# Head norms of the two mixers in the second block: squares summed as two rounded parts, and a later place for the sums

**Profile.** The page is one execution under the profiler, slowest core; times in us unless marked ns, Lnnn a source line. Parts: engine busy times, 40 slices in busy tenths (PEclk is TensorE's granted clock), DMA queues, the critical chain, the costliest instruction groups (busy, mean ns, idle before and its releaser), DMA issues.

```text
span 1252.0 us, 26315 instructions
## 1 busy us (share of the span) xinstructions
PE 1235.3 (99%) x10099; PEld 1181.9 (94%) x10099; DVE 871.1 (70%) x1690; ACT 683.2 (55%) x1329; POOL 140.6 (11%) x142
## 2 busy tenths in 40 slices
PE   7999999999999999999999999999999999999999
PEld 6888999999996789999999889999999899999998
DVE  5888777777666877777677867665664767766543
ACT  5666455554465655555446766554345765555432
POOL 0000400001200031000463004000220002200000
PEclk9999999999999999999999999999999999999999
DMA  8323355534542134454556335555554334554551
GB/s 318 136 102 106 130 172 183 183 126 164 211 147 102 69 116 181 175 177 150 183 218 249 133 122 182 177 193 188 183 186 152 136 104 146 190 194 177 202 172 64
DMA packets 31567, 203.46 MB, mean 163 GB/s; under 512 B 3616, under 2 KB 4640, under 8 KB 10864
## 3 DMA queue, kind: packets, MB, share of 16 engines
q1 hardware_dynamic: 30096, 197.83, 43.9%
q0 software_dynamic: 800, 3.21, 0.7%
q10 hardware_dynamic: 576, 1.11, 0.3%
HBM read 201.09 MB, written 1.05 MB: 161 GB/s over the span
## 4 chain that ended last, share of the span: by engine, by line
PE 92%; DVE 4%; ACT 1%; POOL 1%; issue 1%; DMA 0%; SPq 0%; POOLq 0%; DVEq 0%
PE ps L711 26%; PE ps L712 26%; PE ps L713 26%; DVE w_lo L1782 1%; PE ps L1084 1%; PE ps L1062 1%; PE ps L1116 1%; PE ps L804 1%; PE ps L1101 1%; PE ps L806 1%; PE ps L805 1%; POOL acc L2419 1%; PE ps L926 1%; PE ps L930 1%; POOL sq L2417 1%
## 5 line engine op out<-in xcount | busy, mean ns | idle before, releaser
L1782 DVE TENSOR_TENSOR w_lo<-raw,w_hi 128x1024 fp32r<-128x1024 f32 (+2 forms) x394 | 464.3, 1211 | 95.0 <-ACT w_hi L1306 94.3
L1306 ACT ACTIVATE w_hi<-raw 128x1024 fp32r<-128x1024 f32 (+2 forms) x394 | 379.2, 1002 | 188.9 <-PE ps L713 185.2
L711 PE MATMUL ps<-x_hi,w_hi 128*128 128x256 f32 (+2 forms) x1384 | 399.7, 289 | 9.1 <-DVE w_lo L1782 9.1
L712 PE MATMUL ps<-x_lo,w_hi 128*128 128x256 f32 (+2 forms) x1384 | 393.1, 284 | 0.0
L713 PE MATMUL ps<-x_hi,w_lo 128*128 128x256 f32 (+2 forms) x1384 | 392.5, 284 | 0.0
L711 PEld LDWEIGHTS ps<-x_hi,w_hi 128*128 128x128 f32 x1384 | 261.5, 189 | 13.8 <-issue 12.6
L712 PEld LDWEIGHTS ps<-x_lo,w_hi 128*128 128x128 f32 x1384 | 261.2, 189 | 0.7
L713 PEld LDWEIGHTS ps<-x_hi,w_lo 128*128 128x128 f32 x1384 | 261.3, 189 | 0.0
L711 PE MATMUL ps<-X_x_hi,w_hi 128*128 128x256 f32 (+2 forms) x568 | 162.5, 286 | 0.2 <-DVE X_x_lo L2255 0.2
L712 PE MATMUL ps<-X_x_lo,w_hi 128*128 128x256 f32 (+2 forms) x568 | 161.2, 284 | 0.0
L713 PE MATMUL ps<-X_x_hi,w_lo 128*128 128x256 f32 (+2 forms) x568 | 160.4, 282 | 0.0
(11 more groups left out here) (310 smaller groups left out, 1785.4 us busy)
## 6 DMA issues: line engine op xcount, KB each, us to landing
raw<-in_weights SPq DMA_DIRECT2D x160, 1024.0 KB, 4.8
raw<-in_weights SPq DMA_DIRECT2D x32, 704.0 KB, 3.9
raw<-in_weights SPq DMA_DIRECT2D x4, 832.0 KB, 4.2
E_bias<-in_even_bias POOLq DMA_DIRECT2D x4, 768.0 KB, 8.7
cst<-in_consts SPq DMA_DIRECT2D x1, 1144.0 KB, 5.6
h<-in_tokens ACTq DMA_DIRECT2D x4, 272.0 KB, 6.4
raw<-in_weights SPq DMA_DIRECT2D x2, 512.0 KB, 6.3
out<-h SPq DMA_DIRECT2D x8, 128.0 KB, 4.9
```

The lines of the kernel that those rows point to most:

```text
L711: pe.matmul(target, hi, xs[0], start=start, stop=False)
L712: pe.matmul(target, hi, xs[1], start=False, stop=False)
L1306: act.activation(w_hi[:, to + a:to + b], raw[:, fr + a:fr + b], ACT.Copy).then_inc(hi_made, 1)
L1782: dve.tensor_tensor(w_lo[:, to + a:to + b], raw[:, fr + a:fr + b], w_hi[:, to + a:to + b].bitcast(F32), ALU.subtract).then_inc(lo_made, 1)
```

**Timings so far.**

| what | before |
|---|---|
| median of three runs | 1254.0 us |
| the profiled execution: its own time | 1253.78 us |
| the profiled execution: span in the profile | 1252.0 us |
| TensorE (PE) busy | 1235.3 us, 99% |
| VectorE (DVE) busy | 871.1 us, 70% |
| ScalarE (ACT) busy | 683.2 us, 55% |
| GpSimd (POOL) busy | 140.6 us, 11% |
| share of TensorE in the chain that ended last | 92% |
| granted TensorE clock, every slice | 9 tenths or more of full speed |
| records of head sums on TensorE (line 1062) | 26 in E, 32 in O, two for each sum |

**Computes.**

```python
def rms_norm_2(x, gain):
    xf = x.astype(jnp.float32)
    y = xf * lax.rsqrt(jnp.mean(xf * xf, axis=-1, keepdims=True) + EPS_2)
    return (y * gain.astype(jnp.float32)).astype(x.dtype)

def even_mixer(h, w_in, a_q_gain, a_k_gain, b_q_gain, b_k_gain, b_sinks, w_out):
...
    aq = rms_norm_2(aq.reshape(bsz, seq, N_HEADS_A, HEAD_DIM), a_q_gain)
    ak = rms_norm_2(ak.reshape(bsz, seq, N_HEADS_A, HEAD_DIM), a_k_gain)
...
    bq = rms_norm_2(bq.reshape(bsz, seq, N_HEADS_B, HEAD_DIM), b_q_gain)
    bk = rms_norm_2(bk.reshape(bsz, seq, N_KV_B, HEAD_DIM), b_k_gain)
...
def odd_mixer(h, w_in, b_forget, c_q_gain, c_k_gain, w_out):
...
    q = rms_norm_2(proj[..., :w].reshape(bsz, seq, N_HEADS_C, HEAD_DIM), c_q_gain)
    k = rms_norm_2(proj[..., w:2 * w].reshape(bsz, seq, N_HEADS_C, HEAD_DIM), c_k_gain)
```

**Patch.** The squares of a unit are written twice by ScalarE, once in fp32 and once rounded to fp32r; VectorE subtracts the two to get the rest in fp32r, and TensorE sums both parts in two fp32r passes with a rounded copy of `heads`. In E the sums of blocks 2 to 9 come one block later, in O that of block 2 alone. The sum of unit 4 goes to another PSUM bank (6 in place of 2), with waits that fit. On ScalarE the step that turns the inverse roots into columns (`turned_rstd`) moves ahead by a block in E. On VectorE the first block's final norm (`rebase`) moves from ahead of a block's other steps to behind the head steps.

```diff
+        heads_r = sb("heads_r", P, F32R)
...
         def unit_summed(a, s):
 
-            return [u for u, b in enumerate(a.st.units) if (3 if b < 2 else b + 1) == s]
+            later = range(2, 10) if a.name == "E" else (2,)
+            return [u for u, b in enumerate(a.st.units) if (3 if b < 2 else b + 2 if b in later else b + 1) == s]
 
         def head_bank(u):
-            return {1: 4, 2: 6}.get(u, 2)
+            return {1: 4, 2: 6, 4: 6}.get(u, 2)
...
             def head_sum(a, u):
-                pe.wait_ge(n_sq, a.head + u + 1)
+                pe.wait_ge(n_lo, a.head + u + 1)
                 if u == 0:
+                    pe.wait_ge(heads_made, 1)
                     pe.wait_ge(rcol_made, a.rcol_made + 1)
                 elif u > 2:
-                    pe.wait_ge(n_ln, a.head + (1 if u == 3 else u))
+                    pe.wait_ge(n_ln, a.head + {3: 1, 4: 3}.get(u, u))
                 if a.name == "E" and a.st.units[u] > 5:
                     pe.wait_ge(bv_out, 1)
-                pe.matmul(bank(head_bank(u), 0, SEQ), c_("heads", 0, P), a.o["nsq"][:, (u % 3) * SEQ:(u % 3 + 1) * SEQ],
-                          start=True, stop=True).then_inc(head_sq, 1)
+                at = (u % 3) * SEQ
+                pe.matmul(bank(head_bank(u), 0, SEQ), heads_r[:, :], a.o["nsq_hi"][:, at:at + SEQ], start=True, stop=False)
+                pe.matmul(bank(head_bank(u), 0, SEQ), heads_r[:, :], a.o["nsq_lo"][:, at:at + SEQ], start=False, stop=True)\
+                  .then_inc(head_sq, 1)
...
# ScalarE, in a stage's step s
-                    for u in unit_summed(a, s):
+                    for u in unit_summed(a, s)[:1]:
                         head_rstd(a, u)
...
                     for u in unit_evicted(a, s) if s <= a.last else []:
                         head_square(a, u)
+                    if s == 1 and a.name == "E":
+                        turned_rstd(a)
+                    for u in unit_summed(a, s)[1:]:
+                        head_rstd(a, u)
...
-                    if s == 2 and a.name == "E":
-                        turned_rstd(a)
...
-                act.activation(a.o["nsq"][:, b:b + SEQ], a.o["qk"][:, at:at + SEQ], ACT.Square).then_inc(n_sq, 1)
+                for to in ("nsq", "nsq_hi"):
+                    act.activation(a.o[to][:, b:b + SEQ], a.o["qk"][:, at:at + SEQ], ACT.Square).then_inc(n_sq, 1)
...
+            act.activation(heads_r[:, :], c_("heads", 0, P), ACT.Copy).then_inc(heads_made, 1)
             mixed_stage(ST["e_in"], atE, xE, N["final"])
...
# VectorE, in a stage's step s
-                    elif 6 <= s < 6 + KC:
-                        rebase(s - 6)
...
-                    for u in unit_summed(a, s):
+                    for u in unit_summed(a, s)[:1]:
                         head_scale(a, u)
+                    for u in unit_evicted(a, s) if s <= a.last else []:
+                        head_rest(a, u)
+                    for u in unit_summed(a, s)[1:]:
+                        head_scale(a, u)
+                    if a.name == "E" and 6 <= s < 6 + KC:
+                        rebase(s - 6)
...
+            def head_rest(a, u):
+
+                b = (u % 3) * SEQ
+                dve.wait_ge(n_sq, 2 * (a.head + u + 1))
+                dve.tensor_tensor(a.o["nsq_lo"][:, b:b + SEQ], a.o["nsq"][:, b:b + SEQ], a.o["nsq_hi"][:, b:b + SEQ].bitcast(F32),
+                                  ALU.subtract).then_inc(n_lo, 1)
```

More of the change, by code:

```diff
@@ L266, in program @@
                      ("gate", 2 * SEQ, F32), ("rsq", SEQ, F32))
-        PAIR = (("S", 4 * 384, F32), ("PT", 4 * 384, F32), ("nsq", 3 * SEQ, F32),
+        PAIR = (("S", 4 * 384, F32), ("PT", 4 * 384, F32), ("nsq", 3 * SEQ, F32), ("nsq_hi", 3 * SEQ, F32R), ("nsq_lo", 3 * SEQ, F32R),
                 ("nln", 2 * SEQ, F32), ("nrs", 2 * SEQ, F32), ("rcol", 2, F32))
@@ L340, in program @@
         n_sq = sem("n_sq")
+        n_lo = sem("n_lo")
+        heads_made = sem("heads_made")
         n_ln = sem("n_ln")
@@ L466, in pairs @@
             a.head = take(n_sq, a.n)
-            for s in (n_ln, n_rs, head_sq, qk_done):
+            for s in (n_lo, n_ln, n_rs, head_sq, qk_done):
                 assert take(s, a.n) == a.head
@@ L1054, in head_sum @@
             def head_sum(a, u):
-                pe.wait_ge(n_sq, a.head + u + 1)
+                pe.wait_ge(n_lo, a.head + u + 1)
                 if u == 0:
+                    pe.wait_ge(heads_made, 1)
                     pe.wait_ge(rcol_made, a.rcol_made + 1)
                 elif u > 2:
-                    pe.wait_ge(n_ln, a.head + (1 if u == 3 else u))
+                    pe.wait_ge(n_ln, a.head + {3: 1, 4: 3}.get(u, u))
                 if a.name == "E" and a.st.units[u] > 5:
                     pe.wait_ge(bv_out, 1)
-                pe.matmul(bank(head_bank(u), 0, SEQ), c_("heads", 0, P), a.o["nsq"][:, (u % 3) * SEQ:(u % 3 + 1) * SEQ],
-                          start=True, stop=True).then_inc(head_sq, 1)
+                at = (u % 3) * SEQ
+                pe.matmul(bank(head_bank(u), 0, SEQ), heads_r[:, :], a.o["nsq_hi"][:, at:at + SEQ], start=True, stop=False)
+                pe.matmul(bank(head_bank(u), 0, SEQ), heads_r[:, :], a.o["nsq_lo"][:, at:at + SEQ], start=False, stop=True)\
+                  .then_inc(head_sq, 1)
             def turn_bv(a):
                 pe.wait_ge(freedD, freed_d(a.st, 5))
-                pe.wait_ge(n_ln, a.head + sum(b <= 5 for b in a.st.units))
+                pe.wait_ge(n_ln, a.head + 4)
                 for t in range(2):
@@ L1097, in pair_turn @@
                     pe.wait_ge(pt2_out, a.pt2_out + n)
+                else:
+                    pe.wait_ge(n_ln, a.head + 5)
                 for e in range(2):
@@ L1757, in _ @@
             act.preload_act_table_set("natural_log_exp_and_others")
+            act.wait_ge(consts_in, 16)
+            act.activation(heads_r[:, :], c_("heads", 0, P), ACT.Copy).then_inc(heads_made, 1)
             mixed_stage(ST["e_in"], atE, xE, N["final"])
```

**Estimate beforehand.** TensorE was taken to bound both mixers, so its savings come off the end unless added work makes it wait: 1254.0 - 5.5 + 0.5 = 1249.0 us, with 1247.0 to 1251.6 holding it 8 times in 10.

**Effect.** The edit hardly moved the run time (-0.44%).

The kernel after takes 1248.47 us (median of five runs, 1248.0 to 1249.52) against 1254.0 us before (1253.35 to 1254.54): a ratio of 0.9956, 95% interval 0.9945 to 0.9966. That is 5.5 us less, and it is clear of zero. The predicted time was 1249.0 us.

A forecast was written before the change was run, and what follows sets the result against it.

The forecast's parts named there:

- An fp32 sum costs 0.43 us, two fp32r passes should cost 0.24: On TensorE, per head sum: fp32 costs about 0.43 us, two fp32r passes 0.24 us, saving 0.19 us.
- 29 sums, so 5.5 us, since TensorE is the limit: Even and odd mixer: 0.19 us saved on TensorE for each of 13 + 16 units, 5.5 us off the end.
- VectorE's fullest stretch drops about a microsecond behind and that is absorbed, at half a microsecond of small waits: Even mixer: 0.68 of 18 us free, some four subtractions fall there; about a microsecond behind, absorbed; 0.5 us for new waits.
- The later sums and the norm put behind let the added work be absorbed: Even mixer: sums a block later, weights split blocks ahead and final norm behind urgent steps absorb VectorE's lag of about a microsecond.
- The way to the other side: Odd mixer: TensorE waits 0.83 us at each of 16 sums, 13.3 us, giving 1261.8 us; slower by over 0.2%: chance 0.04.
- the added work of both engines: Per unit: a second square of about 0.41 us on ScalarE and a subtraction of about 0.42 us on VectorE.

**Why the prediction was right.**

The main cause of the 5.5 us is that TensorE, which sets the pace of the odd mixer throughout and of most of the even one, spends 0.24 us on a head sum in place of 0.43 us. With the fp32 product put back, and everything else of the change kept, the kernel took 1253.21 us: 4.7 of the 5.5 us were gone, and the odd mixer was back at its 131.29 us of before. The times of a mixer here run from the fp32 sum over all features with which its stage begins to the next such sum, in one profiled execution of each kernel: 283.40 us before and 281.21 after for the even mixer with the MLP behind it, 131.29 and 128.16 for the odd one.

- *An fp32 sum costs 0.43 us, two fp32r passes should cost 0.24.* Right. Both were read from the distance of starts, and after the change the two passes stand at 0.12 us each. The Trainium skill, in "FP8 and Floating Point Precision", section "TensorE Precision Notes", says that true FP32 takes four passes through the array. The trace comes near that in the price, as a quarter of 0.43 us is 0.107 us and one fp32r pass costs 0.118, though it shows two records for each product and not four. It was right not to read the cost from the records' durations (0.28 us for an fp32r pass that costs 0.12): the Trainium skill, in "Perfetto Trace Analysis", section "Tensor Engine Instruction (MATMUL, LD_WEIGHTS)", says that the end of such a record is estimated, and the trace fits that: with starts 0.12 us apart and records of 0.28 us, two or three records are open at a time, so that their durations add up to more than the time that passes.
- *29 sums, so 5.5 us, since TensorE is the limit.* Right in the odd mixer: it shrank by 3.13 us = 16 x 0.195, and by another 1.87 us = 16 x 0.117 when the second pass was left out. In the even mixer the step holds only in part. It shrank by 2.19 us where 13 sums save 2.54, and leaving out the second pass there brought 0.35 us of the 1.5 that 13 passes cost.
- *VectorE's fullest stretch drops about a microsecond behind and that is absorbed, at half a microsecond of small waits.* This is the step that missed in size. VectorE's fullest stretch went from 17.32 of 18.00 us busy to 17.26 of 17.50, and TensorE then stood for 0.8 us in front of one set of transposes until VectorE had scaled the softmax weights, and for 0.2 us in front of one sum that waits for its subtraction. That is 1.0 us, not 0.5. Moving eight final norms of 0.48 us out of that stretch took the 0.8 us away: the even mixer's stretch went from 281.21 to 280.41 us.
- *The moved places were given no price of their own.* They have one, 0.6 us: with the moved places and the old fp32 sum the even mixer's stretch took 282.79 us in place of 283.40, as two waits of before, 0.4 us at the first sums and 0.2 us at one set of transposes, were gone. For the even mixer that makes 0.6 + 13 x 0.195 - 0.8 - 0.2 = 2.1 us against 2.19 measured. For both mixers the terms of the traces are 29 x 0.195 + 0.6 - 1.0 = 5.3 us, the forecast's were 5.5 - 0.5 = 5.0, and the spans differ by 5.3. So the half microsecond too little for waits and the 0.6 us that were left out oppose each other, and that the total came within half a microsecond of the forecast of 1249.0 us is in part luck.
- *The later sums and the norm put behind let the added work be absorbed.* Right in direction: with the two passes, the final norm and the step that makes columns of the inverse roots in their old places the kernel took 1251.44 us, 3.0 us more. But not where it was thought to matter. The largest waits there came at the first sums of the even mixer: 1.3 us for the step of ScalarE that turns the inverse roots into columns, which stood behind a split of weights and two squares, and 0.9 us at the next sum for its subtraction. Which share of the protection each moved step has was not separated.
- *The way to the other side: square and subtraction ahead of every sum of the odd mixer as a wait, 13.3 us.* It did not come; no sum in the odd mixer waited in the trace after. A block of other passes lies between the store and the sum, and both steps fit into it, the tightest with 0.27 us to spare (a subtraction that ended at 983.87 for a sum at 984.14). With the two passes in all the old places, where the first three sums of the odd mixer come together, the sum behind them waited 0.25 us for its subtraction.

**What to carry to other kernels.**

On an engine that sets the pace, price an operation by the distance between starts in a full stretch; the saving by that price (0.195 us) times the count (16) gives 3.12 us for the odd mixer, and 3.13 were measured. Check first that no other engine is near full in the same stretch. In the even mixer, where VectorE was busy for 17.26 of 17.50 us, the saving was cut off at the next thing that VectorE delivered: a further pass less in each of 13 sums brought 0.35 us in place of 1.5, and the rest showed as a longer wait. Work that nobody waits for is then better put where that second engine has room, which was worth 0.8 us here. Comparing stages by landmarks showed that effect, where the medians of the whole kernel (1248.16 and 1248.47 us) did not set it apart.

**What the runs showed that was not expected.**

- The start of the even mixer moved between 663.79 and 666.15 us in six profiled executions whose work ahead of it is the same but for one small copy on ScalarE. That is more than some of the effects looked for here; behind the last landmark all six took 172.4 us.
- A subtraction on VectorE has a record of 0.42 us, but the next operation starts 0.33 us after it (699.20 and 699.53). Its price on a full VectorE is the smaller number, as it is with the squares on ScalarE (0.30 us between starts, 0.40 in the record). The prediction priced the added work of both engines by the records.
- An fp32 product of 256 columns cost 0.43 us, somewhat less than four fp32r passes with a weight load each (4 x 0.118 = 0.47 us). Why is open.
